# Value and forget-gate projections in one product; causal mask added to the bias row on GpSimd; attention stores issued by SyncE

**Trace summary.** One profiled execution on the slowest core, in us unless ns is written; L12 is line 12 of the kernel. 1 busy time (PEld: TensorE's weight loads), 2 busy tenths in 40 slices (PEclk: granted clock), 3 DMA queues, 4 the chain that ended last, 5 costly groups with the idle time before them and its releaser, 6 DMA issues.

```text
span 3758.6 us, 56867 instructions; the slowest of 8 cores (3750.0 to 3758.6 us)
## 1 busy us (share of the span) xinstructions
PE 3677.1 (98%) x21124; PEld 1832.4 (49%) x21124; DVE 1739.6 (46%) x1692; ACT 1142.5 (30%) x1798; POOL 351.2 (9%) x467
## 2 busy tenths in 40 slices
PE   6999999999999999999999999999999999999999
PEld 6555656656444444444444444444444444444444
DVE  5788988878843333344433333332222322322233
ACT  5677777878731112222111111110001000000001
POOL 1000000000021122222210000000000000000001
PEclk9999999999999999999999999999999999999999
DMA  7566656667774357677885555556665555455568
GB/s 253 129 155 129 142 139 150 159 153 153 166 226 168 136 201 233 242 252 274 248 255 191 192 212 218 185 195 216 196 194 185 202 207 191 179 208 196 179 224 269
DMA packets 422367, 733.03 MB, mean 195 GB/s; under 512 B 333120, under 2 KB 333504, under 8 KB 352592
## 3 DMA queue, kind: packets, MB, share of 16 engines
q1 hardware_dynamic: 380048, 509.11, 44.3%
q0 software_dynamic: 40896, 216.10, 17.5%
q10 hardware_dynamic: 1152, 4.19, 0.3%
HBM read 567.77 MB, written 81.85 MB: 173 GB/s over the span
## 4 chain that ended last, share of the span: by engine, by line
PE 85%; DVE 7%; DMA 4%; issue 3%; ACT 1%; DVEq 0%; POOL 0%; SPq 0%; ACTq 0%; POOLq 0%
PE ps L78 85%; DVE Pr L78 5%; DMA WT<-W 2%; DVE W L78 1%; DMA OT<-OTs 1%; DMA xs<-x 1%; ACT W L78 1%; DMA mixs<-ost 0%; ACT kp L78 0%; DVE lg L78 0%; SPq L78 0%; DVE wbf L78 0%; ACT sqj L78 0%; DVEq L73 0%; POOL OT L78 0%
## 5 line engine op out<-in xcount | busy, mean ns | idle before, releaser
L78 PE MATMUL ps<-u2T,wbf 128*128 128x512 bf16 x5632 | 1215.9, 379 | 0.0
L78 PE MATMUL ps<-uT,wbf 128*128 128x512 bf16 (+1 forms) x4480 | 937.7, 362 | 9.9 <-DVE uT L78 7.7
L78 PEld LDWEIGHTS ps<-u2T,wbf 128*128 128x128 bf16 x5632 | 551.1, 98 | 664.5
L78 DVE CAST wbf<-wst 128x2048 bf16<-128x2048 f32 x426 | 528.3, 1265 | 492.8 <-PE ps L78 418.6
L78 PEld LDWEIGHTS ps<-uT,wbf 128*128 128x128 bf16 x4480 | 413.9, 98 | 454.2 <-issue 14.3
L78 PE MATMUL ps<-wbf,aT 128*128 128x512 bf16 x2464 | 532.1, 379 | 0.0
L78 ACT ACTIVATE sg<-ps 128x512 f32<-128x512 f32 x264 | 155.4, 597 | 1231.0 <-PE ps L78 1192.0
L78 DVE TENSOR_TENSOR aT<-ps,sg 128x512 bf16<-128x512 f32 x176 | 121.6, 691 | 778.2 <-PE ps L78 773.9
L78 PEld LDWEIGHTS ps<-wbf,aT 128*128 128x128 bf16 x2464 | 241.1, 98 | 290.7
L78 DVE TENSOR_TENSOR_SCAN Pr<-kp 128x2047 bf16<-128x2047 f32 (+15 forms) x128 | 310.0, 2422 | 32.2 <-ACT kp L78 22.9
L78 ACT ACTIVATE junk<-ps 128x512 bf16<-128x512 f32 x128 | 76.6, 598 | 789.0 <-DVE ost L78 736.0
(11 more groups left out here) (97 smaller groups left out, 2044.0 us busy)
## 6 DMA issues: line engine op xcount, KB each, us to landing
wst<-wfg_t SPq DMA_DIRECT2D x88, 1024.0 KB, 7.4
wst<-wfu_t SPq DMA_DIRECT2D x88, 1024.0 KB, 5.1
wst<-wfd_t SPq DMA_DIRECT2D x88, 1024.0 KB, 6.0
wst<-wg_t SPq DMA_DIRECT2D x56, 1024.0 KB, 7.3
wst<-wqkv_t POOLq DMA_DIRECT2D x42, 1024.0 KB, 6.0
wst<-wo_t SPq DMA_DIRECT2D x32, 1024.0 KB, 6.4
wst<-wb_t SPq DMA_DIRECT2D x30, 1024.0 KB, 7.6
xs<-x SPq DMA_DIRECT2D x16, 1024.0 KB, 10.7
```

The source lines that it names most:

```text
L78: ins = getattr(eng, meth)(**kw)
```

**Old kernel.**

| quantity | value |
|---|---|
| time, median of 3 runs | 3766.15 us (3765.7 to 3767.99) |
| time of the profiled execution | 3760.13 us |
| its span, slowest core | 3758.6 us (cores 3750.0 to 3758.6) |
| TensorE busy | 3677.1 us, 98% of the span |
| VectorE busy | 1739.6 us, 46% |
| ScalarE busy | 1142.5 us, 30% |
| GpSimd busy | 351.2 us, 9% |
| chain of waits, share of TensorE | 85% |

**Task.**

```python
def forgetting_block(q_blk, k, v, cum_q, cum_k, q_start):
    logits = jnp.einsum("bhqd,bhkd->bhqk", q_blk, k).astype(jnp.float32) * (HEAD_DIM ** -0.5)
    logits = logits + cum_q[..., :, None] - cum_k[..., None, :]
    t_idx = q_start + jnp.arange(tq)[:, None]
    s_idx = jnp.arange(tk)[None, :]
    logits = jnp.where(s_idx <= t_idx, logits, -jnp.inf)
    p = jax.nn.softmax(logits, axis=-1)
    return jnp.einsum("bhqk,bhkd->bhqd", p.astype(v.dtype), v)

def token_mixer(u, w_in, b_forget, w_branch_sb, w_branch_fox, w_out):
    proj = u @ w_in                                                  # [B,S,D_IN]
    q_sb, k_sb, v_sb, q_fx, k_fx, v_fx, f_logit, g_sb, g_fx = jnp.split(proj, SPLIT_POINTS, axis=-1)
    ...
    log_f = jax.nn.log_sigmoid((f_logit + b_forget).astype(jnp.float32))   # [B,S,Hf]
    cum = lax.cumsum(log_f.transpose(0, 2, 1), axis=2)                # [B,Hf,S]
    ...   # 8 stick-breaking heads, 8 forgetting heads, each of width 128, causal
    merged = jax.nn.sigmoid(g_sb) * (o_sb @ w_branch_sb) + jax.nn.sigmoid(g_fx) * (o_fx @ w_branch_fox)
    return merged @ w_out

def reference(x, ...):
    mix = token_mixer(rms_norm(h, norm_mix_pre), ...)
    h = h + rms_norm(mix, norm_mix_post)
    ff = swiglu(rms_norm(h, norm_ffn_pre), ...)                       # D_FF = 5632
    return h + rms_norm(ff, norm_ffn_post)
```

**Patch.**

- V of head 0 and F become one product of 136 columns: the weights of both lie in the new tile `wvf`; GpSimd casts the V part, VectorE the F part. The result goes to PSUM three blocks at a time, in banks 1 and 4 in turn, and VectorE copies out V and, into `zf`, the gate columns.
- In the forgetting heads TensorE's mask product is dropped. `mask_next` adds the mask in place to the 128 bias values of the next row's diagonal block, on GpSimd (for the last four rows of the last head on VectorE).
- The stores of the attention's outputs are issued by SyncE instead of GpSimd.
- The constants `cf` shrink and are loaded behind the first blocks; the epsilon comes from a memset. In the front, the products of a block lag behind its transposes by other amounts.

```diff
     def small_loads():
         kb.dma(SP, bfg.ds, bfg.t[:, :], bf_d, writes=[bfg.r])
         kb.dma(SP, wf32.ds, wf32.t[:, :, :], wf_t, writes=[wf32.r])
-
-    kb.dma(SP, cf.ds, cf.t[:, :], cf_d, writes=[cf.r])
+        kb.dma(SP, cf.ds, cf.t[:, :], cf_d, writes=[cf.r])
+
+    epsr = Slot(kb, "epsr", [128, 1], F32)
+    kb.op(DVE, "memset", dict(ap=epsr.t[:, :], constant=EPS), writes=[epsr.r])
...
-    def f_block(blk):
-        calls = [("matmul", dict(out=bF[:, blk:128:NB], lhsT=uTs(k, blk * 128, (blk + 1) * 128),
-                                 rhs=wfb.t[:, k, :], start=(k == 0), stop=(k == KC - 1))) for k in range(KC)]
-        kb.group(PE, calls, reads=[uTr[blk], uTg[blk], wfb.r], writes=[rF])
...
         def v(i):
-            bt, br_ = banks[1]
-            kb.group(PE, [("matmul", dict(out=bt[:, i % 4 * 128:(i % 4 + 1) * 128], lhsT=uTs(k, i * 128, (i + 1) * 128),
-                                          rhs=w3[2].t[:, k, :], start=(k == 0), stop=(k == KC - 1)))
-                          for k in range(KC)], reads=[w3[2].r, uTr[i], uTg[i]], writes=[br_])
-            if i % 4 == 3:
-                copy_out(1, V.t[:, i - 3:i + 1, :].rearrange("p a b -> p (a b)"), bt[:, :], 1.0, [br_, V.r])
+            m = i % 3
+            b_ = (1, 4)[i // 3 % 2]
+            bt, br_ = banks[b_]
+            kb.group(PE, [("matmul", dict(out=bt[:, m * 136:(m + 1) * 136], lhsT=uTs(k, i * 128, (i + 1) * 128),
+                                          rhs=wvf.t[:, k, :], start=(k == 0), stop=(k == KC - 1)))
+                          for k in range(KC)], reads=[wvf.r, uTr[i], uTg[i]], writes=[br_])
+            if m == 2 or i == NB - 1:
+                src_ = bt[:, 0:(m + 1) * 136].rearrange("p (a b) -> p a b", b=136)
+                kb.op(DVE, "tensor_copy", dict(out=V.t[:, i - m:i + 1, :], in_=src_[:, :, 0:128]), writes=[br_, V.r])
+                kb.op(DVE, "tensor_copy", dict(out=zf.t[:, :].rearrange("p (h b) -> p b h", b=NB)[:, i - m:i + 1, :],
+                                               in_=src_[:, :, 128:136]), writes=[br_, zf.r])
...
-            ws.add(wqkv_t[br_ * 24 + j * 8 + h_], wbf[len(ws.items) % 4])
+            first = len(ws.items) == 2
+            ws.add(wqkv_t[br_ * 24 + j * 8 + h_], wvf if first else wbf[len(ws.items) % 4], None if first else False)
     xload(0)
     kb.dma(SP, g1.ds, g1.t[:, :], grow[0], writes=[g1.r])
-    small_loads()
     for i in range(1, 4):
         xload(i)
         ws.load()
+        if i == 1:
+            small_loads()
...
-    FSEQ = {1: "K0 F0 K1 F1", 2: "Q0 Q1 K2 F2 Q2", 3: "V0 V1 V2 K3 F3 Q3"}
+    FSEQ = {1: "K0 K1", 2: "Q0 Q1 K2 Q2", 3: "V0 V1 V2 K3 Q3"}
     todo = []
     for i in range(4, NB):
-        todo += [f"{n_}{i}" for n_ in "KFQV"]
+        todo += [f"{n_}{i}" for n_ in "KQV"]
...
         if i == 0:
-            kb.op(DVE, "tensor_copy", dict(out=wfb.t[:, :, :], in_=wf32.t[:, :, :]), reads=[wf32.r], writes=[wfb.r])
+            kb.op(DVE, "tensor_copy", dict(out=wvf.t[:, :, 128:136], in_=wf32.t[:, :, :]), reads=[wf32.r], writes=[wvf.r])
...
-            m_ = todo.index(f"V{i}") + 1 - min(i - 3, 4)
+            m_ = todo.index(f"V{i}") + 1 - min(i - 3, 3)
...
+    def mask_next(h, i):
+        L = fx["Lhi"] if i >= 8 else fx["Llo"][h % 2]
+        blk = L.t[:, (i % 8) * 128:(i % 8 + 1) * 128]
+        kb.op(DVE if h == NH - 1 and i < 4 else POOL, "tensor_tensor", dict(out=blk, in0=blk, in1=mfx_bf, op=ALU.add),
+              reads=[cbf.r], writes=[L.r])
...
-            dg = e == 128 * (i + 1)
+            dg = e == 128 * (i + 1) and hx < NH
...
-                kb.dma(POOL, ost.ds, OTs[hx, :, c * 512:(c + 1) * 512], ost.t[:, :], reads=[ost.r], writes=[OT_res[hx][c]])
+                kb.dma(SP, ost.ds, OTs[hx, :, c * 512:(c + 1) * 512], ost.t[:, :], reads=[ost.r], writes=[OT_res[hx][c]])
...
         kb.op(DVE, "tensor_tensor", dict(out=lg.t[:, a:b], in0=t[:, 0:b - a], in1=L.t[:, 0:b - a], op=ALU.add),
               reads=[L.r], writes=rs + [lg.r])
+        if a if i > 8 else last:
+            if i:
+                mask_next(h, i - 1)
+            elif h + 1 < NH:
+                mask_next(h + 1, NB - 1)
```

More of the change, by code:

```diff
@@ L275, in pump @@
             sl = self.at[self.nc]
-            kb.op(self.ce, "tensor_copy", dict(out=dst.t[:, :, :].rearrange("p a b -> p (a b)"),
-                                              in_=sl.t[:, :, :].rearrange("p a b -> p (a b)")),
-                  reads=[sl.r], writes=[dst.r])
+            if own is None:
+                kb.op(self.ce, "tensor_copy", dict(out=dst.t[:, :, 0:128], in_=sl.t[:, :, :]), reads=[sl.r], writes=[dst.r])
+            else:
+                kb.op(self.ce, "tensor_copy", dict(out=dst.t[:, :, :].rearrange("p a b -> p (a b)"),
+                                                  in_=sl.t[:, :, :].rearrange("p a b -> p (a b)")),
+                      reads=[sl.r], writes=[dst.r])
             self.nc += 1
@@ L301, in build_nc @@
     G["cbf_d"] = nc.dram_tensor("cbf", [128, 3 * 128], BF16, kind="ExternalInput").ap()
-    G["cf_d"] = nc.dram_tensor("cf32", [128, 4 * 128 + 1], F32, kind="ExternalInput").ap()
+    G["cf_d"] = nc.dram_tensor("cf32", [128, 3 * 128], F32, kind="ExternalInput").ap()
     G["x"] = nc.dram_tensor("x", [S, D], F32, kind="ExternalInput").ap()
@@ L361, in _emit @@
     cbf = Slot(kb, "cbf", [128, 3 * 128], BF16, dma=True)
-    cf = Slot(kb, "cf", [128, 4 * 128 + 1], F32, dma=True)
+    cf = Slot(kb, "cf", [128, 3 * 128], F32, dma=True)
     bfg = Slot(kb, "bfg", [128, 128], F32, dma=True)
@@ L376, in _emit @@
     pre_f = cf.t[:, 256:384]
-    eps_f = cf.t[:, 512:513]
+    eps_f = epsr.t[:, :]
     ssum = Slot(kb, "ssum", [128, 64], F32)
@@ L381, in _emit @@
     wf32 = Slot(kb, "wf32", [128, KC, 8], F32, dma=True)
-    wfb = Slot(kb, "wfb", [128, KC, 8], BF16)
     zf = Slot(kb, "zf", [128, 128], F32)
@@ L437, in _emit @@
     rs1 = Slot(kb, "rs1", [128, 64], F32)
+    wvf = Slot(kb, "wvf", [128, KC, 136], BF16)
     OT_res = [[Res(f"OT{hh}_{c}") for c in range(NCH)] for hh in range(2 * NH)]
@@ L450, in front_block @@
         kb.op(ACT, "activation", dict(out=rs1.t[:, 16 + i:17 + i], in_=rs1.t[:, i:i + 1], func=AF.Ln, scale=1.0 / D,
-                                      bias=eps_f), reads=[cf.r], writes=[rs1r[i]])
+                                      bias=eps_f), reads=[epsr.r], writes=[rs1r[i]])
         kb.op(ACT, "activation", dict(out=rs1.t[:, 32 + i:33 + i], in_=rs1.t[:, 16 + i:17 + i], func=AF.Exp, scale=-0.5),
@@ L475, in front_turn @@
                 kb.op(DVE, "tensor_copy", dict(out=dst, in_=src), writes=[br_, uTg[i]])
-    bF, rF = banks[4]
-    def f_block(blk):
-        calls = [("matmul", dict(out=bF[:, blk:128:NB], lhsT=uTs(k, blk * 128, (blk + 1) * 128),
-                                 rhs=wfb.t[:, k, :], start=(k == 0), stop=(k == KC - 1))) for k in range(KC)]
-        kb.group(PE, calls, reads=[uTr[blk], uTg[blk], wfb.r], writes=[rF])
     evq = []
@@ L519, in g0 @@
         def g0():
-            kb.op(DVE, "tensor_tensor", dict(out=zf.t[:, :], in0=bF[:, 0:128], in1=bfg.t[:, :], op=ALU.add),
-                  reads=[bfg.r], writes=[rF, zf.r])
+            kb.op(DVE, "tensor_tensor", dict(out=zf.t[:, :], in0=zf.t[:, :], in1=bfg.t[:, :], op=ALU.add),
+                  reads=[bfg.r], writes=[zf.r])
             kb.op(DVE, "tensor_scalar", dict(out=za.t[:, :], in0=zf.t[:, :], scalar1=-1.0, scalar2=None, op0=ALU.mult),
@@ L635, in v @@
         def v(i):
-            bt, br_ = banks[1]
-            kb.group(PE, [("matmul", dict(out=bt[:, i % 4 * 128:(i % 4 + 1) * 128], lhsT=uTs(k, i * 128, (i + 1) * 128),
-                                          rhs=w3[2].t[:, k, :], start=(k == 0), stop=(k == KC - 1)))
-                          for k in range(KC)], reads=[w3[2].r, uTr[i], uTg[i]], writes=[br_])
-            if i % 4 == 3:
-                copy_out(1, V.t[:, i - 3:i + 1, :].rearrange("p a b -> p (a b)"), bt[:, :], 1.0, [br_, V.r])
-        return {"K": lambda i: qk(i, 0, w3[0], kT, 1.0), "Q": lambda i: qk(i, 5, w3[1], qT, SCALE), "V": v, "F": f_block}
+            m = i % 3
[9 more added lines that the diff above has]
+                                               in_=src_[:, :, 128:136]), writes=[br_, zf.r])
+        return {"K": lambda i: qk(i, 0, w3[0], kT, 1.0), "Q": lambda i: qk(i, 5, w3[1], qT, SCALE), "V": v}
     ws = WStream(kb, wst + [wsx], SP)
@@ L752, in Zp @@
             if dg:
-                calls.append(("matmul", dict(out=t[:, e - 128 - a:e - a], lhsT=ident_bf, rhs=msb_bf if hx < NH else mfx_bf,
+                calls.append(("matmul", dict(out=t[:, e - 128 - a:e - a], lhsT=ident_bf, rhs=msb_bf,
                                              start=False, stop=True, skip_group_check=True)))
@@ L967, in _emit @@
             fox_setup()
+            mask_next(0, NB - 1)
         if g == 30:
@@ L1040, in rstd_cols @@
         kb.op(ACT, "activation", dict(out=dst.t[:, c0:c1], in_=src, func=AF.Ln, scale=1.0 / D, bias=eps_f),
```

(5 more changed lines are left out.)

**After the run.** Slower: a run takes 0.54% more time than it did.

The changed kernel takes 3783.4 us (median of 15 runs) against 3765.7 us (median of 15 runs of the kernel before, taken beside it). The ratio is 1.0054, with a 95% interval of 1.0038 to 1.0071: 0.54% slower, some 20 us.

A forecast was written before the change was run, and what follows sets the result against it. TensorE was taken to bound nearly all that the change touches, except the first 50 us of the front, which wait for data. 3766.15 + 2 (front) - 6 (forgetting heads) + 0 (stores) gave about 3762 us, range 3753 to 3771 us.

The forecast's parts named there:

- front +2 us: Front: from 4 us faster to 6 us slower, likeliest +2 us, from less TensorE work against a new wait of VectorE.
- forgetting heads -6 us: Forgetting heads: 7.2 us of TensorE go with the mask products, 1 us is given back; sum -6 us.
- stores 0: Stores of the attention's outputs on SyncE: they stand behind work that ScalarE does in order anyway, 0 us.
- The 128 mask products that go: Forgetting heads: 128 mask products of 128 columns, 0.056 us each, free 7.2 us of TensorE, most of it kept.
- may lengthen the waits of short rows: I give back 1 us: Forgetting heads: GpSimd's additions lie between two rows' additions on VectorE and may lengthen short rows' waits, costing 1 us.
- 7.1 and 5.9 us in 600 us: Forgetting heads: TensorE waits only 7.1 us for VectorE's additions and 5.9 us for transposed rows, so most is kept.
- the new wait of VectorE: Front: the gate cast waits for GpSimd's third cast; block 2 starts 9.5 us late, some 7 us reaching TensorE's queue.
- 5.7 us were forecast as the most: Front: dropped gate groups remove 6.6 us of TensorE, wider value groups return 0.9 us; 5.7 us go if TensorE bounds.

**Why the prediction was wrong.**

The forecast was 3762 us, 4 us faster: front +2 us, forgetting heads -6 us, stores 0. Measured was 0.54% slower, some 20 us; by the profiles the front and the stick-breaking heads gave +6.6 us and the forgetting heads +14.85 us.

The main cause: GpSimd's new addition of the mask, 0.42 us long and released only by VectorE's last addition of the row, stands in GpSimd's list ahead of the load of the next head's bias row `Lhi`, once per head. It moved that load from 0.79 us ahead of a row's transposing transfer to 0.27 us behind it. Both then landed late (load 11.4 instead of 7.5 us, transfer 12.5 instead of 8.4 us, medians of 56), the row buffers came free late, and ScalarE, VectorE and TensorE waited one after the other. With only the load put back ahead of the addition, the forgetting heads took 454.25 us instead of 473.35 us, and the kernel went from a ratio of 1.0054 to 1.0000.

Step by step:

- The 128 mask products that go were forecast to free 7.2 us of TensorE: right. With the mask left out altogether the heads took 451.6 us against 458.5 us before, 6.9 us less.
- GpSimd's additions "may lengthen the waits of short rows: I give back 1 us": the step that failed. It counted the additions only as time between two additions of VectorE. With the load in its old place they cost 2.65 us in all (454.25 against 451.6 us), and even these show hardly in waits of TensorE (11.7 against 11.3 us) but in matmuls at a lower granted clock (0.985 against 0.996). It didn't ask what else stands in GpSimd's list behind them. The order that they forced cost 19.1 us more, and the sum for the heads was -6 us forecast, +14.85 us measured.
- How those 14.85 us come about: TensorE's waits between the first and the last addition into `lg` rose from 11.7 to 26.2 us (mean of the cores). Its busy time there did not fall (447.2 us before, 447.7 us after, median), though with the mask left out it was 439.9 us: the dropped products are gone from it, and in their place stand 7.8 us by which the other matmuls ran slower, as the 32 matmuls behind a stop of 3.31 us did (3.62 instead of 1.95 us, granted clock 0.58 in the 6 us behind it). The mean granted clock in the heads was 0.993 before, 0.978 after and 0.996 with the mask left out (medians); the forecast had no term for it. In sum 14.5 + 7.8 - 7.2 = 15.1 us, near the 14.85 us measured.
- The waits of TensorE that were to show how much of this would be kept, 7.1 and 5.9 us in 600 us: the window of 800 to 1400 us was read as if all of it were forgetting heads. These end at 1058 us there, and in the 258 us up to then TensorE waited 13.2 us for additions, maxima and transposed rows. The misreading did no harm by itself, as the 6.9 us above show.
- The front: the new wait of VectorE, whose cast of the gate columns has to wait for GpSimd's cast into the same tile, was forecast at the right place and size (block 2 scaled at about 35.2 us; it was 34.98 us). The forecast of +2 us for the front was near: the attention began 3.6 us later, and 1.3 to 3.8 us later if one goes by all the profiles with either front. With that cast put behind the scaling of block 3, and mask and stores left as before, it began at 98.7 us against 105.95 us, so the wait is worth 7.25 us, and the rest of the front's change brings the start 4 to 6 us forward (old fronts: 102.65 to 104.7 us), where 5.7 us were forecast as the most. Some 3 us more came in the stick-breaking heads, whose code isn't changed (490.0 us before, 493.1 us after; 491.15 and 490.25 us in the two other profiles with the old front); four of the five profiles with the changed front show 492.3 us or more, the fifth 490.35 us. Why is open.
- The stores on SyncE, forecast at 0: right by themselves (with only the stores moved the ratio was 1.0002, the heads took 458.55 us). But together with the mask they count. With the mask alone and the stores left on GpSimd the heads took 478.75 us, since the additions then queued behind stores that waited up to 7.32 us for ScalarE.

**What to carry to other kernels.**

Before work is given to an engine with time to spare, read its list of instructions, not its busy share: GpSimd was busy 9% of the span, but its list also times the transfers that it issues, and anything put ahead of an issue, or behind a store that waits, is moved. Where a load is due beside a transfer that others wait for, look at the issue times of both; a shift of 1.1 us cost each of the two some 4 us here. And where two engines fill halves of one tile, the dependence is on the tile: put the in-order engine's half as late as its first reader allows, or give it a tile of its own.

**What the hardware showed.**

- A 512 KB load issued by GpSimd and transposing transfers issued by SyncE slow each other by an amount that hangs on their order. All 56 loads of the full change came just behind a transfer, and 46 of these transfers took over 10 us. Of the 56 before 48 came ahead, with no transfer over 10 us. The other 8, all in the last head, came behind by themselves: the two that were 0.57 and 0.58 us behind met transfers of 12.9 and 14.5 us (the first is the stop at 976.22 us in the chain before), the six that were 1.4 to 1.65 us behind transfers of 6.5 to 9.3 us. In the eight profiles together (448 loads) the transfer took over 10 us in 19 of 327 cases with the load issued ahead and in 89 of 121 with it behind. In the place shown for the full change the load took 13.8 us and in that before 7.6 us, for the same bytes. In both places a weight load of 1 MB, issued 0.55 us (before) or 1.61 us (after) ahead, was under way too. In the one head with no weight load near it the load landed in 4.2 to 4.7 us where it was 1.2 us ahead of the transfer (before), and in 6.0 to 9.4 us where it was 0.2 us behind (after), so the order counted there too, but less. What in the DMA engines makes the order count was not tried.
- The Trainium skill (DMA: Bandwidth & Descriptors, "Queues, rings and completion order") has each DMA engine take turns between the queues that have work, a packet at a time. The two kinds of transfer do go through different queues here (the profile's page lists q0 and q1), but no run shows the turns, and that rule alone was not tested as the cause.
- A stop of TensorE of 3.31 us was followed by 32 matmuls that took 1.67 us more than the 32 of the same form ahead of it, at a granted clock of 0.58; the waits alone leave this out.
- With all eight cores multiplying, the mean granted clock before the change was 0.995 or 0.996 on every core of the profiled run, next to the 2.4 GHz level.
